# A state-space stage with TensorE's matmuls grouped by tile shape, and the turned modulation read one step later

## What was changed

Within a step TensorE's order becomes: chunk inputs, the turned modulation of the step before, `u` columns, mixing, outputs from inside the chunks, transposes, modulation, outputs from the carried states. The outputs of both pairs are formed kind by kind instead of pair by pair, and a bank's `start` is given with the first pair alone. ScalarE copies the transposed weights before the modulation rows; VectorE takes the turned modulation after it has used the chunk inputs.

```diff
@@ ScalarE
                     u_gelu(n)
+                if s + 1 < PR // SB:
+                    g_columns(s + 1)
                 modulation_rows(4 + s)
                 if s:
                     y_gelu(s - 1)
-                if s + 1 < PR // SB:
-                    g_columns(s + 1)
@@ TensorE
-            def outputs(s):
-                pe.wait_ge(S["h_done"], s + 1)
+            def y_place(n, i):
+                return B[1 + 2 * n][:, CH * i:CH * i + CH]
+
+            def outputs_inside(s):
                 if s:
                     pe.wait_ge(S["y_sb"], s)
                 for i in range(SB):
-                    gp = SB * s + i
-                    o = [B[1 + 2 * n][:, CH * i:CH * i + CH] for n in range(2)]
                     for n in range(2):
-                        T.matmul(o[n], MT[:, 2 * gp + n], U[:, 2 * gp + n], start=True, stop=False)
+                        g = 2 * (SB * s + i) + n
+                        T.matmul(y_place(n, i), MT[:, g], U[:, g], start=(i == 0), stop=False)
+
+            def outputs_carried(s):
+                pe.wait_ge(S["h_done"], s + 1)
+                for i in range(SB):
                     for r in range(2):
                         for n in range(2):
-                            last = T.matmul(o[n], W[SS * n:SS * n + SS, r, gp, 1:L + 1, :], H[SS * n:SS * n + SS, s % 2, r, i],
-                                            start=False, stop=(r == 1))
+                            last = T.matmul(y_place(n, i), W[SS * n:SS * n + SS, r, SB * s + i, 1:L + 1, :],
+                                            H[SS * n:SS * n + SS, s % 2, r, i], start=False, stop=(i == SB - 1 and r == 1))
                 last.then_inc(S["y_ps"], 1)
...
                 chunk_inputs(s)
+                if s:
+                    modulation_turned(3 + s)
                 for n in U_OF_STEP[s]:
                     u_columns(n)
                 for t in MIX_OF_STEP[s]:
                     mix(t)
-                modulation(4 + s)
                 if s == 1:
                     pe.wait_ge(S["mt_placed"], 16 * L)
                 if s:
-                    outputs(s - 1)
+                    outputs_inside(s - 1)
                 if s + 1 < PR // SB:
                     g_turned(s + 1)
-                modulation_turned(4 + s)
-            outputs(7)
+                modulation(4 + s)
+                if s:
+                    outputs_carried(s - 1)
+            modulation_turned(11)
+            outputs_inside(7)
+            outputs_carried(7)
@@ VectorE
-                if s:
-                    modulation(3 + s)
                 lk(tt(p0, hs, l8r, ALU.mult))
...
                 tt(fs[:, :, 1:NC, sl].rearrange("p r b g -> p r g b"), p0, vin[:, :, :, CP + 1:CH:2], ALU.add).then_inc(S["v5_used"], 1)
+                if s:
+                    modulation(3 + s)
```

## The computation

```python
mod = (jax.nn.silu(c) @ w_ada + b_ada)[:, None, :]
shift_m, scale_m, gate_m, shift_f, scale_f, gate_f = jnp.split(mod, 6, axis=-1)
...
bu_re = jnp.einsum('blgq,gpq->blgp', u, bb_re)          # 32 groups of 16 channels, 64 states
bu_im = jnp.einsum('blgq,gpq->blgp', u, bb_im)
p_re, p_im, h_re, h_im = lax.associative_scan(s5_combine, elems, axis=1)
y = (jnp.einsum('blgp,gqp->blgq', h_re, c_re) - jnp.einsum('blgp,gqp->blgq', h_im, c_im) + d_skip * u)
...
a_out = u_half * (w_spatial @ v_half + b_spatial)       # gated mixer
x = x + gate_m * (concat(a_out, glu(gelu(y))) @ w_out)
x = x + gate_f * moe(...)                               # 16 experts, two per position
```

## Baseline

| | before |
|---|---|
| timed runs, median (lowest to highest) | 962.35 us (959.62 to 964.95, 3 runs) |
| span of the profiled execution | 961.1 us |
| TensorE busy | 912.5 us (95%) |
| VectorE busy | 701.6 us (73%) |
| ScalarE busy | 458.8 us (48%) |
| mean granted TensorE clock | 0.988 |
| the eight state-space steps, by the chain of waits | 186 to 292 us |

### Profiler output for the unedited kernel

One profiled execution on the slowest core, in us unless ns is written; L12 is line 12 of the kernel. 1 busy time (PEld: TensorE's weight loads), 2 busy tenths in 40 slices (PEclk: granted clock), 3 DMA queues, 4 the chain that ended last, 5 costly groups with the idle time before them and its releaser, 6 DMA issues.

```text
span 961.1 us, 14984 instructions
## 1 busy us (share of the span) xinstructions
PE 912.5 (95%) x5211; PEld 731.9 (76%) x5211; DVE 701.6 (73%) x1252; ACT 458.8 (48%) x752; POOL 143.8 (15%) x188
## 2 busy tenths in 40 slices
PE   3799999999999999999799999999999999999995
PEld 3469987566667788886378899999998889989742
DVE  3489575888664555556888788888887879879658
ACT  6472433311115632224336466666666676566553
POOL 6000101332220320000011001111102020111240
PEclk9899999999999999999899999999999999999998
DMA  9932299354457799717257688888889899899676
GB/s 298 384 107 43 45 107 196 118 200 162 141 187 268 251 209 228 241 44 271 81 167 238 214 299 283 270 260 273 257 288 333 279 333 311 281 307 335 228 241 250
DMA packets 134015, 216.90 MB, mean 226 GB/s; under 512 B 24405, under 2 KB 82465, under 8 KB 133945
## 3 DMA queue, kind: packets, MB, share of 16 engines
q1 hardware_dynamic: 103288, 155.17, 50.5%
q0 software_dynamic: 11360, 36.89, 13.9%
q10 hardware_dynamic: 19312, 24.13, 7.4%
HBM read 174.14 MB, written 40.80 MB: 224 GB/s over the span
## 4 chain that ended last, share of the span: by engine, by line
PE 77%; DVE 8%; DMA 5%; ACT 3%; SPq 3%; issue 3%; ACTq 0%; DVEq 0%
PE bank L1357 13%; PE bank L1363 8%; PE bank L1127 6%; PE bank L1358 6%; PE bank L1379 4%; PE bank L1286 4%; DVE arena L1487 4%; PE bank L1288 3%; PE bank L1287 3%; PE bank L1226 3%; DMA arena<-in_w_ada_dram 2%; PE bank L1086 2%; SPq L371 2%; PE bank L1011 2%; PE bank L1443 2%
## 5 line engine op out<-in xcount | busy, mean ns | idle before, releaser
L1487 DVE TENSOR_TENSOR w_lo<-w_raw,w_hi 128x1024 fp32r<-128x1024 f32 x192 | 227.2, 1220 | 35.2 <-ACT w_hi L854 33.2
L1357 PE MATMUL bank<-x_hl,w_hi 128*128 128x320 f32 (+2 forms) x768 | 214.8, 357 | 1.5 <-DVE arena L1955 0.9
L854 ACT CAST w_hi<-w_raw 128x1024 fp32r<-128x1024 f32 x192 | 191.1, 1052 | 33.2 <-DVE arena L1487 19.2
L1358 PE MATMUL bank<-x_hl,w_lo 128*128 128x160 f32 (+2 forms) x768 | 189.2, 246 | 0.0
L1357 PEld LDWEIGHTS bank<-x_hl,w_hi 128*128 128x128 f32 x768 | 144.4, 188 | 6.2 <-DVE x_hl L1487 1.4
L1358 PEld LDWEIGHTS bank<-x_hl,w_lo 128*128 128x128 f32 x768 | 146.8, 191 | 0.4
L1487 DVE TENSOR_TENSOR arena<-arena 128x512 f32<-128x512 f32 (+12 forms) x256 | 123.5, 485 | 26.8 <-ACT arena L820 17.3
L1487 DVE TENSOR_TENSOR arena<-bank,arena 128x512 f32<-128x512 f32 (+4 forms) x60 | 38.5, 667 | 48.0 <-PE bank L1288 33.9
L1127 PE MATMUL bank<-arena 128*128 128x384 f32 x192 | 64.5, 491 | 2.1 <-ACT arena L752 1.1
L1286 PE MATMUL bank<-wo_hi,m_hi 128*128 128x512 f32 x144 | 57.0, 396 | 0.6 <-issue 0.6
L1127 PEld LDWEIGHTS bank<-arena 128*128 128x128 f32 x192 | 35.7, 190 | 27.0 <-DMA arena<-in_w_in_dram 1.4
(11 more groups left out here) (365 smaller groups left out, 1715.9 us busy)
## 6 DMA issues: line engine op xcount, KB each, us to landing
w_raw<-in_w_gate_dram SPq DMA_DIRECT2D x64, 512.0 KB, 6.4
w_raw<-in_w_up_dram SPq DMA_DIRECT2D x64, 512.0 KB, 5.3
w_raw<-in_w_down_dram SPq DMA_DIRECT2D x64, 512.0 KB, 4.4
arena<-in_w_ada_dram SPq DMA_DIRECT2D x12, 2048.0 KB, 8.6
expert_rows<-arena POOLq DMA_DIRECT2D x1, 8704.0 KB, 48.6
expert_rows<-arena ACTq DMA_DIRECT2D x13, 512.0 KB, 5.5
h_scratch<-arena ACTq DMA_DIRECT2D x9, 512.0 KB, 7.0
out_dram<-arena SPq DMA_DIRECT2D x9, 512.0 KB, 3.4
```

The costliest lines, as they stand in the source:

```text
L854: a.copy(w_hi[n], w_raw[n]).then_inc(S["hi_done"], 1)
L1357: T.matmul(both, w_h, x, start=first, stop=False)
L1358: return T.matmul(o[:, 0:n], w_l, x_hl[:, k, 0, 0:n], start=False, stop=last)
L1487: return v.tensor_tensor(o, a, b, op)
```

## Expected

TensorE was taken to bound the state-space stage. 30 changes x 0.2 = 6.0 us, with step 0's 0.59 us wait 6.6, less about 0.6 for queued stores: net 6.0, so 956.4 us, 8 times in 10 between 952.5 and 961.0.

## On the chip

The kernel now needs 0.58% less time.

| | before | after |
|---|---|---|
| timed runs, median (lowest to highest), 10 runs each | 964.33 us (959.62 to 967.76) | 959.04 us (957.71 to 963.20) |
| ratio, 95% interval | | 0.9942 (0.9924 to 0.9961) |
| span of the profiled execution | 961.1 us | 958.4 us (its own time 960.06 us) |
| TensorE, from the `u` block of step 0 to the end of the last outputs | 177.25 to 291.69: 114.44 us | 180.23 to 289.22: 108.99 us |
| the same start to the last part of the GLU | 177.25 to 302.96: 125.71 us | 180.23 to 300.08: 119.85 us |

By the ratio the kernel is faster by 0.58% (0.39 to 0.76%), 5.6 us of 964.33; the two medians lie 5.3 us apart. Between the two profiles the state-space stretch is 5.45 us shorter, and nothing behind the start of the GLU's last part gives that back. The spans differ by 2.7 us only, because the stretch began 3.0 us later in the profiled execution of after.

A forecast was written before the change was run, and what follows sets the result against it.

The forecast's parts named there:

- TensorE bounds the stage: State-space stage: the chain of waits runs almost unbroken through TensorE's matmuls, so whatever they lose is on the path.
- A change of shape costs about 0.2 us: TensorE's output groups and weight loads: each change of tile shape costs about 0.2 us; output groups take 0.69, not 0.50.
- Four changes fewer in a step, 0.8 us: Steps 1 to 6 of the state-space stage: each loses four changes of tile shape, so TensorE gains 0.8 us.
- ScalarE's copy of the modulation rows in step 0, 0.59 us off the path: Step 0: TensorE's 0.59 us wait for this copy goes when the rows are read a step later.
- About 0.6 us given back by stores in a queue: Outputs of groups 6 and 7 come closer together; eight store issues each, 0.41 us apiece, may queue, returning about 0.6 us.
- VectorE doesn't take over: State-space steps: VectorE's slack of 2.7 us a step is larger than the 0.8 us that TensorE gains.
- The strongest way to slower: Some 28 kept changes, now joining narrow shapes, cost 0.4 us more each: 11 us added, about 967 us; slower had 0.06.
- main term: State-space stage with the last outputs: 30 fewer changes of tile shape on TensorE at 0.2 us each, 6.0 us.

## Review

### Why the prediction was right, and where three of its terms were not

The prediction was 6.0 us less (956.4 from the 962.35 then known), and the measured difference is 5.6 us by the ratio of ten runs each (3.8 to 7.3; the medians are 959.04 and 964.33). The main cause of the measured outcome is that TensorE changes its tile shape less often in a stage in which it sets the pace. From the `u` block of step 0 to the end of the last outputs TensorE took 114.44 us before. Grouping the outputs kind by kind alone shortened this stretch to 111.15 us, the whole change to 108.99 us; putting two changes of shape a step back into the changed kernel, by cutting the outputs from the carried states in two halves, with the same work and no new wait, made it 111.38 us.

- **TensorE bounds the stage: right.** Its pieces follow one another without a gap before and after (a step of 13.38 and of 12.72 us), so what each loses is on the path.
- **A change of shape costs about 0.2 us: right for the output groups and the turned modulation, not everywhere.** Eight records of 128x144 take 0.98 us behind the same shape and 1.18 us behind the 32-column modulation. The transposes pay 0.15 us, a `u` block 0.10. The Trainium skill, TensorEngine Tiling (Array Packing), section "Key Properties", says that changing the tiling mode drains TensorE; the trace agrees in that each change priced here took 0.10 to 0.20 us, though it doesn't show what TensorE does in that time.
- **Four changes fewer in a step, 0.8 us: mis-sized; it was 0.65 us.** The count was right, and three of the four, ahead of output groups, gave 0.20 us each. But the one ahead of the transposes gave 0.15, and a kept change moved from ahead of the long `u` block, where it cost 0.10 us, to ahead of the short turned modulation, where it costs 0.20. Steps 1 to 6 gained 3.97 us, not 4.8; step 7 with the last outputs, five changes fewer, gained 1.14 where 1.0 was forecast.
- **ScalarE's copy of the modulation rows in step 0, 0.59 us off the path: failed.** That wait is gone, but the transposes of step 0 had run in its shadow and now take 0.44 us of their own on the path. Step 0 went from 10.18 to 9.84 us, 0.34 us, where the wait and one change had been put at 0.8.
- **About 0.6 us given back by stores in a queue: not seen.** The last stores did queue: the GELU of the last outputs ended at 290.05 and their first store was issued at 290.48. Yet from the end of the last outputs to the last part of the GLU it took 11.27 us before and 10.86 after, and 10.47 and 11.14 us in two of the experiments, the outputs kind by kind alone and the split carried outputs. That trip varies by more than the term, so one profile each can't show whether the queue cost anything.
- **VectorE doesn't take over: right, with less to spare than was thought.** The 2.7 us of wait a step were a mean: five of the seven waits for the turned modulation were 1.02 to 1.63 us, the other two 4.11 and 7.42. In the changed kernel VectorE waits in only two of six steps, and part of the time became slower instructions: it is busy for 11.83 us of a step of 12.72, against 10.90 of 13.38 before. From step 2 to step 5 it went through a step without a wait in 12.05 to 12.35 us, so 0.4 to 0.7 us were left.
- **The strongest way to slower, that the kept changes between narrow shapes cost more: didn't happen.** The weight loads stand idle for 0.84 us behind the 32-column group as before, and the 64-row group's entry costs the usual 0.20 us.

So the forecast stood on a sound main term, 30 changes at one price, that was a fifth too large together with the step 0 term (6.6 us forecast, 5.45 measured), and on a give-back that no profile shows. The two errors partly cancelled, and that 6.0 came so close to 5.6 is in part luck.

One thing the forecast didn't see could have turned the result. The turned modulation was the cover under which ScalarE ran a GELU and a copy before the chunk inputs, with 0.14 us to spare. Moving it alone left TensorE waiting 0.70 us a step and the kernel at 1.0081 of before; the changed kernel with ScalarE's old order had a stretch of 121.80 us in its one execution. The change works because modulation and carried outputs now fill that gap (1.85 + 1.18 us) and because ScalarE copies first.

### What to carry to other kernels

Where TensorE sets the pace with short matmuls in several tile shapes, read each group's length behind the same shape and behind another: the difference, here 0.10 to 0.20 us, is what an order by shape saves, and a kept change cost least here ahead of the longest group, the `u` block. Before moving a group away, look at what the other engines do under it: here the gap that it left had to be filled and the instruction that it had covered had to come earlier in its own engine's order, as filling alone left a stretch of 121.80 us. And when a wait disappears from the path, count what had run in its shadow.

### What the runs showed of the hardware that was not expected

**VectorE's instructions were slower where GpSimd worked beside them.** Its groups in steps 1 to 6, 187 to 272 us (busy us, mean ns, idle), before:

```profile
L1487 DVE TENSOR_TENSOR arena<-arena,bank 128x512 f32<-128x512 f32 x17 | 11.7, 687 | 0.6
...
L1487 DVE TENSOR_TENSOR arena<-arena 128x256 f32<-128x256 f32 x24 | 10.2, 424 | 0.6
L1487 DVE TENSOR_TENSOR arena<-arena 128x512 f32<-128x512 f32 x12 | 8.3, 692 | 0.4
L1487 DVE TENSOR_TENSOR arena<-arena 128x16 f32<-128x16 f32 x26 | 6.8, 262 | 0.9
```

and after:

```profile
L1497 DVE TENSOR_TENSOR arena<-arena 128x256 f32<-128x256 f32 x26 | 14.4, 555 | 0.7
L1497 DVE TENSOR_TENSOR arena<-arena,bank 128x512 f32<-128x512 f32 x19 | 13.1, 687 | 8.3 <-PE bank L1162 7.7
L1497 DVE TENSOR_TENSOR arena<-arena 128x512 f32<-128x512 f32 x14 | 11.5, 819 | 0.5
...
L1497 DVE TENSOR_TENSOR arena<-arena 128x16 f32<-128x16 f32 x27 | 4.7, 175 | 0.9
```

The long operations with both inputs in SBUF went from 424 to 555 and from 692 to 819 ns; those with one input in a PSUM bank stayed at 687. The short ones of 16 elements went the other way, from 262 to 175 ns. GpSimd starts its products when the transposes are done. In one step of before VectorE's four operations of 512 elements ran from 219.58 us in 2.34 us, and GpSimd began at 224.97; in the same step of after they ran from 221.83 us in 3.35 us, with GpSimd beside them from 222.34. About half of the short ones ran beside GpSimd in before: in one step of before a pair took 0.78 us from 239.98 us, with GpSimd at work, and the next pair 0.39 us from 243.05, when GpSimd had ended at 242.7. The Trainium skill, GPSIMD Engine Reference, section "Specifications", says that GpSimd shares its SBUF interfaces with VectorE, with contention where a VectorE instruction has two SBUF inputs or uses two ports; these rows agree for two SBUF inputs. No run moved GpSimd's work alone, so this rests on which operations it fell beside in the two traces.

**With the granted clock of TensorE single executions shifted by some us.** In the profile of after the clock was 0.77 in the mean from 30 to 60 us, against 0.94 in that of before, and the stretch began 3.0 us later. It was 0.77 again in the changed kernel with ScalarE's old order, whose stretch began at 180.25, and 0.89 to 0.94 in the other experiments, which began at 177.6 to 177.9; a later start came with more of that early time at 1.2 GHz instead of 2.4.

**Waits were followed by a lower clock in one execution.** In the kernel with ScalarE's old order, the `u` blocks at 265 and 282 us (stretch, busy us by engine, then PEclk, DMA share, GB/s):

```profile
246.80:257.20 10.40, 10.40 (x35) 6.16 (x35) 7.74 (x25) 0.49 (x1) 0.00 (x0) 1.00 0.34 121
265.22:272.10 6.88, 6.88 (x19) 3.93 (x19) 6.37 (x18) 0.00 (x0) 0.00 (x0) 0.77 0.53 184
281.84:293.96 12.12, 12.12 (x35) 6.96 (x35) 6.99 (x21) 0.49 (x1) 0.41 (x1) 0.86 0.44 150
```

TensorE had stood idle for 1.2 us ahead of the chunk inputs of step 1 and for 1.3 us ahead of those of each later step, and the granted clock was 1.00 up to 257 us, 0.77 and 0.86 here. In the kernel with the turned modulation alone moved, with idle times of 0.7 us, it stayed at 1.00 from 264 to 273 us. One profile of each doesn't make this more than an observation.
